# All products of the depthwise convolution on VectorE, and three 80x1 products with a per-row scalar

## The diff under test

GpSimd's part "conv" is gone. VectorE forms the products of the 64 prompt frames itself in "convsum", just ahead of those of the 16 sample frames, and does not wait for GpSimd any more. In the head chain two products with the same 80x1 factor become one tensor_scalar operation with two per-row scalars, and the product after the power becomes a tensor_scalar operation too.

```diff
--- before.py
+++ after.py
@@ -119,9 +119,7 @@
 TAGS[slot("wc", 1)] += [("turn", HEADS - 1)]
 
 for kk_ in range(KT):
-    s_ = slot("kv", 1 + kk_ // 4, kk_ % 4)
-    TAGS[s_] += [("conv", kk_)]
-    PRE[s_ + 1] += [("convsum", kk_)]
+    PRE[slot("kv", 1 + kk_ // 4, kk_ % 4 + 1)] += [("convsum", kk_)]
 TAGS[slot("kv", 3, 0)] += [("lnback", 0)]
 PRE[slot("wm", 1)] += [("tmg", 0)]
 PRE[slot("wo", 0)] += [("tmg", 1)]
@@ -514,15 +512,6 @@
                         root(rsc[:, c_], msc[:, c_], "ms", h + 1, "rs")
                     if part == "read":
                         root(sm[:, 4:5], sm[:, 3:4], "hvar", h + 1, "hrt")
-                    if part == "conv":
-
-                        if h == 0:
-                            g.wait_ge(sem("u"), 4)
-                            g.wait_ge(sem("cache_in"), 16)
-                            g.wait_ge(sem("taps_in"), 16)
-                            g.wait_ge(sem("cols"), 3)
-                        wait(g, "cv", h - 1)
-                        windows(g, h, 0, LP, 0).then_inc(sem("prod"), 1)
                     if part == "lnfwd":
                         root(st[:, 1:2], st[:, 0:1], "lnvar", 1, "lnrt")
                     if part == "mixed":
@@ -943,12 +932,11 @@
                         V.inc(dve.bn_aggr(sm[:, 6:8], sm[:, 8:14]))
                         V.link(tt(sm[:, 0:1], sm[:, 0:1], colo[:, EMN, h:h + 1], ALU.max))
                         V.link(dve.reciprocal(sm[:, 1:2], sm[:, 0:1]))
-                        V.link(tt(sm[:, 2:3], sm[:, 7:8], sm[:, 1:2], ALU.mult))
-                        V.link(tt(sm[:, 3:4], sm[:, 2:3], sm[:, 1:2], ALU.mult))
-                        V.link(ts(sm[:, 3:4], sm[:, 3:4], EPS, None, ALU.add))
+                        V.link(ts(sm[:, 2:3], sm[:, 7:8], sm[:, 1:2], sm[:, 1:2], ALU.mult, ALU.mult))
+                        V.link(ts(sm[:, 3:4], sm[:, 2:3], EPS, None, ALU.add))
                         dve.sem_inc(sem("hvar"), 1)
                         dve.wait_ge(sem("hrt"), h + 1)
-                        V.link(tt(sm[:, 4:5], sm[:, 4:5], sm[:, 1:2], ALU.mult))
+                        V.link(ts(sm[:, 4:5], sm[:, 4:5], sm[:, 1:2], None, ALU.mult))
                         V.link(stt(sm[:, 5:6], sm[:, 6:7], -1.0, sm[:, 4:5], ALU.mult, ALU.mult))
                         V.link(ts(ND[:, 0:DH], ND[:, 0:DH], sm[:, 4:5], sm[:, 5:6], ALU.mult, ALU.add))
                         g_gone(dve, ("o", h // 2, 0))
@@ -961,11 +949,12 @@
                     if part == "convsum":
                         if h == 0:
                             dve.wait_ge(sem("cache_in"), 16)
+                            dve.wait_ge(sem("taps_in"), 16)
                             dve.wait_ge(sem("u"), 4)
                             dve.wait_ge(sem("cols"), 3)
                         wait(dve, "cv", h - 1)
+                        V.inc(windows(dve, h, 0, LP, 0))
                         V.link(windows(dve, h, LP, LB, PAD + LP))
-                        dve.wait_ge(sem("prod"), h + 1)
                         dve.tensor_reduce(CV[:, h, :], prod[h % 2], AX.X, ALU.add).then_inc(sem("cv"), 1)
                         if h == KT - 1:
                             dve.wait_ge(sem("cv"), KT)
```

## The program it belongs to

```python
padded = jnp.concatenate([conv_buf.astype(u.dtype), u], axis=1)
cv = depthwise_conv_valid(padded, conv_w, conv_b)        # CONV_W = 31 taps per channel
cv = jax.nn.silu(layernorm(cv, ln_g, ln_b))
...
h = num / jnp.maximum(jnp.abs(den), jnp.exp(-m))[..., None]
...
mu = jnp.mean(hm, axis=-1, keepdims=True)
hc = hm - mu
hm = hc * lax.rsqrt(jnp.mean(hc * hc, axis=-1, keepdims=True) + EPS)
```

## The kernel as it stood

| | before |
|---|---|
| median of 3 runs | 418.99 us (418.36 to 419.13) |
| the profiled execution | 418.04 us |
| its span on the slowest core | 416.1 us |
| TensorE busy | 373.7 us (90%) |
| VectorE busy | 314.8 us (76%) |
| ScalarE busy | 224.4 us (54%) |
| GpSimd busy | 51.7 us (12%), of it 37.7 us in 8 products of the convolution |
| chain that ended last | PE 51%, DVE 23%, issue 12%, DMA 6% |

### Profiler output for the unedited kernel

One profiled execution on the slowest core, in us unless ns is written; L12 is line 12 of the kernel. 1 busy time (PEld: TensorE's weight loads), 2 busy tenths in 40 slices (PEclk: granted clock), 3 DMA queues, 4 the chain that ended last, 5 costly groups with the idle time before them and its releaser, 6 DMA issues.

```text
span 416.1 us, 5188 instructions; the slowest of 8 cores (410.8 to 416.1 us)
## 1 busy us (share of the span) xinstructions
PE 373.7 (90%) x1650; PEld 259.3 (62%) x1650; DVE 314.8 (76%) x318; ACT 224.4 (54%) x237; POOL 51.7 (12%) x27
## 2 busy tenths in 40 slices
PE   6899798788999985999919999998899999999894
PEld 4677575565767754677617776764566666666562
DVE  2877849997569999489996271569987898997882
ACT  2567359647515180641404454675575787775760
POOL 0040000000026540073420000000002000000000
PEclk9699898896999996999968999999999999999999
DMA  6999648966530464304498005859985999999961
GB/s 129 335 291 325 213 152 290 309 248 212 203 102 0 153 228 176 103 0 151 107 29 255 2 22 166 289 208 332 315 276 194 317 309 347 346 336 352 334 238 32
DMA packets 18329, 87.63 MB, mean 211 GB/s; under 512 B 4972, under 2 KB 5484, under 8 KB 8960
## 3 DMA queue, kind: packets, MB, share of 16 engines
q1 hardware_dynamic: 18304, 87.31, 65.9%
HBM read 84.62 MB, written 2.68 MB: 210 GB/s over the span
## 4 chain that ended last, share of the span: by engine, by line
PE 51%; DVE 23%; issue 12%; DMA 6%; ACT 4%; SPq 2%; POOL 1%; DVEq 1%; POOLq 0%; ACTq 0%
PE g L1074 40%; PE pair L1074 9%; DVE LO L739 9%; DVE sm L951 4%; DMA RAW<-wts 3%; DMA WK<-xp 3%; PE t L1078 1%; DVE WK L407 1%; ACT HI L537 1%; DVE SS L759 1%; DVE KV L1029 1%; ACT WK L537 1%; DVE CV L969 1%; SPq L426 1%; SPq L422 1%
## 5 line engine op out<-in xcount | busy, mean ns | idle before, releaser
L739 DVE TENSOR_TENSOR LO<-RAW,HI 128x2048 fp32r<-128x2048 f32 (+2 forms) x82 | 180.6, 2226 | 10.7 <-ACT HI L537 9.2
L537 ACT ACTIVATE HI<-RAW 128x2048 fp32r<-128x2048 f32 (+2 forms) x82 | 145.8, 1787 | 43.6 <-PE g L1074 22.1
L1074 PE MATMUL g<-HI,XOH 128*80 128x512 f32 (+2 forms) x128 | 54.7, 427 | 4.6 <-DVE LO L739 4.6
L1074 PE MATMUL g<-HI,XOL 128*80 128x512 f32 (+2 forms) x128 | 53.3, 416 | 0.0
L1074 PE MATMUL g<-LO,XOH 128*80 128x512 f32 (+2 forms) x128 | 52.9, 414 | 0.0
L1074 PE MATMUL g<-HI,XPH 128*128 128x512 f32 x96 | 40.4, 421 | 3.8 <-DVE LO L739 3.3
L407 POOL TENSOR_TENSOR WK<-U,cst_sb 128x1984 f32<-128x1984 f32 x8 | 37.7, 4717 | 25.7 <-DVE CV L969 25.7
L1074 PE MATMUL g<-LO,XPH 128*128 128x512 f32 x96 | 39.1, 407 | 0.0
L1074 PE MATMUL g<-HI,XPL 128*128 128x512 f32 x96 | 38.9, 405 | 0.0
L1074 PEld LDWEIGHTS g<-HI,XOH 128*80 128x80 f32 (+2 forms) x128 | 22.4, 175 | 14.0 <-issue 6.5
L685 ACT ACTIVATE KV<-g 128x512 f32<-128x512 f32 x12 | 7.2, 600 | 40.3 <-PE g L1074 40.3
(11 more groups left out here) (230 smaller groups left out, 538.8 us busy)
## 6 DMA issues: line engine op xcount, KB each, us to landing
RAW<-wts SPq DMA_DIRECT2D x72, 1024.0 KB, 8.0
RAW<-wts SPq DMA_DIRECT2D x6, 512.0 KB, 12.5
CTD<-ctd SPq DMA_DIRECT2D x1, 1028.0 KB, 25.9
ctp_o<-CTP SPq DMA_DIRECT2D x4, 257.0 KB
ctd_o<-CTD SPq DMA_DIRECT2D x4, 257.0 KB
WK<-xp SPq DMA_DIRECT2D x4, 256.0 KB, 9.2
RAW<-wts SPq DMA_DIRECT2D x4, 256.0 KB, 7.8
WK<-xo SPq DMA_DIRECT2D x1, 632.0 KB, 13.2
```

The lines of the kernel that those rows point to most:

```text
L537: act.activation(o, i, fn, **kw).then_inc(sem(name), 1)
L739: tt(LO[:, s, c], RAW[:, s, c], HI[:, n % HR, c].bitcast(F32), ALU.subtract).then_inc(sem("w_lo"), 1)
L1074: return pe.matmul(o, w, x, start=start, stop=stop)
```

## Timing with the edit

The edit saved 0.74% of the run time.

The kernel after takes 416.44 us (median of 12 runs) against 419.34 us for the kernel before beside it; the ratio is 0.9926, 95% interval 0.9899 to 0.9952. That is about 3.1 us less (2.0 to 4.2), a third of the 9.5 us that were forecast. In some executions one die of the chip runs at a lower granted clock; the ratios here leave those out, and in the last experiment's trace, where cores 0 and 1 are disturbed, core 5 is read.

The account below looks back on a forecast made before the run. VectorE was taken to limit both passes: 13.1 us removed less 8.7 us added gives 4.4 us per pass, some 8.8 us, perhaps 9.5 us with the dropped step and less idling; predicted 409.5 us, range 406.5 to 413.5 us.

Parts of the forecast that it names:

- the 9.5 us that were forecast: Whole kernel: some 8.8 us saved over two passes, perhaps 9.5 us with the dropped 80x1 step and less idling.
- What bounds the two passes: Passes 120-161 and 176-217 us: VectorE limits; its savings move TensorE directly, up to TensorE's waits of 6.8 and 8.9 us.
- Why VectorE was slow there: Head chain, remainders and 32x512 addition: VectorE waits while GpSimd works; about 8.0 + 4.0 + 1.1 = 13.1 us removed per pass.
- What the moved products cost: Convolution in each pass: four 128x1984 products added on VectorE, about 2.2 us each, 8.7 us together.
- Both should arrive whole: End of both passes: net 4.4 us per pass, less than either TensorE wait, reaches TensorE fully; some 8.8 us.
- The dropped 80x1 step: Head chain: one 80x1 step fewer per pass; with less idling it lifts the gain from 8.8 to perhaps 9.5 us.
- Less idling before TensorE's clock falls: TensorE's waits: less idling before its clock falls; with the dropped step, lifts the gain from 8.8 to perhaps 9.5 us.
- the rest would simply start earlier: Behind the passes: the rest just starts earlier, DMA queues idling 229-250 us; some gain may be lost where weights arrive last.

Follow-up runs that it names:

- the last experiment: The kernel after, with 1 of 64 prompt frames multiplied in six of eight convolution blocks, the other 63 frames' products left out; ratio 0.9636 to before.

## Review

### Why the prediction was wrong

**What bounds the two passes: right behind the update of the state, wrong ahead of it.** The prediction said that VectorE sets the length of a pass, that TensorE waits at the end of each, and that whatever VectorE saves moves TensorE. Behind the update, where the convolution stands, this holds. With three quarters of the moved products left out, each pass became 2.0 us shorter for every block left out; of TensorE's waits of 4.6 and 7.1 us, 0.5 us and nothing were left. What happened ahead of the update is told below.

**Why VectorE was slow there: right.** The prediction said that VectorE has to wait while GpSimd multiplies. With GpSimd's products gone, the 80x1 product fell from 8.18 to 0.21 us, the two remainders from 8.5 to 4.48 us, and the 32x512 addition from 1.73 to 0.67 us: 13.0 us in a pass, where 13.1 us were forecast. With GpSimd's products kept and only the form of the 80x1 products changed, the stall moved to the next instruction with two operands in SBUF (7.85 us, ending with GpSimd's product to 0.01 us), and the time stayed at 0.998 of before. The Trainium skill, page "SBUF — State Buffer", section "SBUF: two separate sides", says that a GpSimd operation that reads SBUF and a VectorE operation with two SBUF inputs exclude each other for whole instructions; this trace agrees, with 8.18 us in place of 0.16 us. The tensor_scalar with a per-row scalar ran in 0.21 us during GpSimd's product.

**What the moved products cost: right.** Forecast were 2.2 us of VectorE for each block, measured are 2.15 us, 8.6 us in a pass.

**"Both should arrive whole": this step failed.** The sum gave 13.1 - 8.7 = 4.4 us per pass and took all of it as TensorE's gain, because VectorE's order is fixed and TensorE waits longer than that. It looked only at TensorE's waits for VectorE, and not at what VectorE itself needs on the way. Right behind the stalled chain stand the update of the state and, in the first pass, copies ahead of it, which read matmuls of TensorE. Before, those for the update had ended 5.4 us before the stalled VectorE came to it, so this dependence showed in no wait. Once the stall was gone, VectorE came 2.5 us (first pass) and 2.7 us (second pass) too early and stood still. The removed 8.0 us were worth only 5.3 to 5.5 us, and a pass gained 13.0 - 8.6 - 2.6, about 2 us: TensorE's waits fell from 6.8 to 4.6 us and from 8.9 to 7.1 us. This is the main cause of the small gain, and a run shows it: with only the first convolution block of each pass put ahead of that wait, the gaps were gone, the passes took 2.7 and 2.8 us less, and the kernel took 406.8 us, 0.973 of before. The trace of before already held the number: with 5.4 us in place of 8.0 us for the stall, the forecast's own sum gives 1.8 us a pass, some 3.6 us in all. The dropped 80x1 step disappeared in the same wait: with the old forms and all products on VectorE, VectorE stood there for 2.65 us in place of 2.73 us, and the time was 0.988 of before (two executions), its interval overlapping that of the full change.

**"Less idling before TensorE's clock falls": wrong for this size of change.** The prediction added up to 0.7 us for this and the dropped step; some 0.9 us was lost instead. The wait that is left at the end of the first pass, 4.6 us, was still followed by the lower clock level, and the stretch between the passes took 17.3 us (median of the cores) where it had taken 16.4 us. TensorE's first sixteen matmuls behind the wait show where: up to the start of the next ones it took 5.4 us before and 6.2 us after, and the granted clock in it was 0.54 to 0.70 before and 0.54 to 0.59 after. Before, the clock had fallen while TensorE still stood: in the 2 us that end 1.6 us ahead of these matmuls it was at 0.50 to 0.65 on seven of the eight cores, and at 0.92 to 1.00 on all of them after. So more of the stretch at the lower level now lay over work. Only a much shorter wait helped: with a block of the convolution put ahead of the update of the state it was 1.9 us, the clock stayed at 1.00 on four cores and was 0.67 in this place on the other four, and the stretch between the passes took 16.05 us.

**That the rest would simply start earlier: right.** From the end of the second pass to the end of the program it took 200.6 us before and after on the slowest core, and 199.6 and 200.0 us in the median of the cores, which differ by up to 2 us. No loss to the weights is seen beyond that.

### What to carry to other kernels

Before a stall is priced at its full length, go down the stalled engine's own list and ask of each following instruction when its inputs were ready: the slack of one that needs another engine (the time from its input being ready to its start, 5.4 us here) caps what the stall ahead of it is worth, and work without such an input should be put there. A long instruction of few elements that ends with another engine's is a stall and not a cost; changing the form of that one instruction only hands the stall to the next with the same operands.

### What the runs showed of the hardware

In these traces the VectorE instructions that were held up while GpSimd multiplied all had two SBUF operands. The sum over the taps, with one operand, took 2.74 us in all eight blocks of the kernel before, also when GpSimd multiplied at its side (from 151.29 us, inside GpSimd's product from 150.68 to 155.13 us). The hold is mutual: where VectorE's remainder started first, at 194.03 us, GpSimd's product took 6.13 us and not the 4.1 us that it took at its fastest, and VectorE's second remainder then waited for its end. Two products of GpSimd in a row, 8.3 us, left VectorE no way in between them.
